# A two-layer hybrid decoder step on one core: two heads' compressed values at once, the first norm's factors turned by themselves, and four pieces of work at other places

## What was changed

The last drive of layer 0 goes from job 11 to job 12; the second gate tile of job 14 goes to job 16; the squares of the first row tile of layer 1 go from job 13 to job 12. The compressed-value products of two pairs of heads are issued together, into `bankO` and `bankY`, and odd pairs then use `bankY`. The transposes of the per-layer input rows go from inside the output projection to the place before it. The rows of `g_attn` get a semaphore and a transpose of their own at the start, and the other parameters are turned after the last input tile.

```diff
-STEPS_AT = ((3, 5, 6, 7, 8, 9, 10, 11), (3, 4, 5, 6, 7, 8, 9, 10))
+STEPS_AT = ((3, 5, 6, 7, 8, 9, 10, 12), (3, 4, 5, 6, 7, 8, 9, 10))
+SQUARES_AT = ((13, 13), (12, 13))
...
-ACT_PRO, DVE_PRO = 4, 5
+ACT_PRO, DVE_PRO = 4, 6
...
+        g_in = sem("g_in")
...
             def params_turned(L, dve_bank):
-                pe.wait_ge(params_in, L * 128 + 128)
+                pe.wait_ge(params_in, L * 128 + 112)
...
             def prologue(L, act_bank, dve_bank, next_chunk, mm):
                 pe.wait_ge(ident_in, 32)
+                pe.wait_ge(g_in, 16)
+                pe.transpose(dve_bank()[:, 0:KD], prm_rows[0:KD, :], ident[0:KD, 0:KD]).then_inc(dve_ready, 1)
                 pe.wait_ge(x_in, 32)
                 for k in range(KD):
                     if k == 2:
                         pe.wait_ge(x1_in, 16)
-                    if k == 6:
-                        params_turned(0, dve_bank)
...
+                params_turned(0, dve_bank)
...
                     if jobs in GATES_AT[L]:
-                        gates(2)
+                        gates(1 if jobs == 14 else 2)
+                    if jobs == 16 and 14 in GATES_AT[L]:
+                        gates(1)
...
                     pe.wait_ge(act_freed, probs_turned(L, 4 * c + 3))
                     pe.wait_ge(o_taken, L * 5 + c + 2)
-                    o = [bankO[64 * g:64 * g + 64, :] for g in range(KV)]
+                    if c % 2 == 0:
+                        for j, y in enumerate((bankO, bankY)):
+                            for g in range(KV):
+                                a = 64 * j + 32 * g
+                                pe.matmul(y[64 * g:64 * g + 64, 0:SEQ], vprompt[a:a + NCMP, HD * g:HD * g + HD], pcmp[a:a + NCMP, SEQ * (c // 2):SEQ * (c // 2) + SEQ],
+                                          start=True, stop=False, skip_group_check=True)
+                    o = [(bankO, bankY)[c % 2][64 * g:64 * g + 64, :] for g in range(KV)]
                     pt = turned[c % 2]
-                    for g in range(KV):
-                        a = 64 * (c % 2) + 32 * g
-                        pe.matmul(o[g][:, 0:SEQ], vprompt[a:a + NCMP, HD * g:HD * g + HD], pcmp[a:a + NCMP, SEQ * (c // 2):SEQ * (c // 2) + SEQ],
-                                  start=True, stop=False, skip_group_check=True)
...
+                pe.wait_ge(ple_in, L * 32 + 32)
+                for k in range(2):
+                    bank = act_bank()
+                    for t in range(2):
+                        pe.transpose(bank[:, P * t:P * t + P], p_rows[:, t, P * k:P * k + P], ident)
+                    pe.transpose(bank[:, SEQ:NT], p_rows[0:NB, 2, P * k:P * k + P], ident[0:NB, 0:NB]).then_inc(act_ready, 1)
                 pe.wait_ge(merged, L * KD + KD)
                 for i in range(4):
                     columns(256, 2, sg[:, 0], KD, dve_bank, dve_ready)
-                    if i == 2:
-                        pe.wait_ge(ple_in, L * 32 + 32)
...
# ScalarE: prologue, squares, and where the turned input rows are copied
             for k in range(0, KD, 2):
                 fn(hT[:, k, :], take(0)[:, 0:NT]).then_inc(act_freed, 1)
-                if k == 6:
-                    steps(0)
             squares(0, 0, hg_ready, lambda k: k + 1)
+            steps(0)
...
-                    if jobs == 13:
-                        z_squares(0)
-                        z_squares(1)
+                    for t in range(2):
+                        if jobs == SQUARES_AT[L][t]:
+                            z_squares(t)
...
+                for k in range(2):
+                    fn(pT[:, k, :], take(base)[:, 0:NT]).then_inc(act_freed, 1)
...
-                squares(L, 1, dve_freed, lambda k: dve_jobs(L, "w_o", k + 1), range(6))
-                for k in range(2):
-                    fn(pT[:, k, :], take(base)[:, 0:NT]).then_inc(act_freed, 1)
-                squares(L, 1, dve_freed, lambda k: dve_jobs(L, "w_o", k + 1), range(6, KD))
+                squares(L, 1, dve_freed, lambda k: dve_jobs(L, "w_o", k + 1))
...
# VectorE: prologue
-            x_tile(1)
-            x_tile(3)
-            x_tile(5)
+            dve.tensor_copy(prm2[:, 0, 0:KD], take(0)[:, 0:KD]).then_inc(dve_freed, 1)
+            for k in range(1, KD, 2):
+                x_tile(k)
+                dve.wait_ge(act_freed, (k + 1) // 2)
+                dve.wait_ge(dve_freed, n[0])
+                gained(0, 0, k - 1)
+                gained(0, 0, k)
             prep_steps(0)
             prep_params(0, 0)
-            for k in range(KD):
-                if k == 6:
-                    x_tile(7)
-                if k % 2 == 0:
-                    dve.wait_ge(act_freed, k // 2 + 1)
-                elif k == 7:
-                    dve.wait_ge(dve_freed, n[0])
-                gained(0, 0, k)
```

More of the change, by code:

```diff
@@ L133, in params_taken @@
 def params_taken(L):
-    return 4 if L == 0 else dve_jobs(L - 1, "down", DOWN_PREP[0] + 1 + 1)
+    return 6 if L == 0 else dve_jobs(L - 1, "down", DOWN_PREP[0] + 1 + 1)
 def direct_taken(L):
@@ L144, in qkv_jobs @@
 def qkv_jobs(L, j):
-    return min(j + 1, JOBS) + max(0, j + 1 - LAG[L]) + 4 * (j >= U_AT) + 4 * (L == 0 and j >= B_AT[0]) + 2 * sum(g <= j for g in GATES_AT[L])
+    return min(j + 1, JOBS) + max(0, j + 1 - LAG[L]) + 4 * (j >= U_AT) + 4 * (L == 0 and j >= B_AT[0]) + sum(2 - (g == 14) for g in GATES_AT[L] if g <= j) + (14 in GATES_AT[L] and j >= 16)
 def caches_turned(L, s):
@@ L1288, in small_parameters @@
                 for j, g in enumerate(("g_attn", "g_ffn", "g_ple")):
-                    load(prm_rows[KD * j:KD * j + KD, :], A[g].rearrange("l (k p) -> (l k) p", p=P)[ds(L * KD, KD), :], params_in)
+                    load(prm_rows[KD * j:KD * j + KD, :], A[g].rearrange("l (k p) -> (l k) p", p=P)[ds(L * KD, KD), :], g_in if L + j == 0 else params_in)
                 for e in range(2):
@@ L1533, in _ @@
                         act_.wait_ge(o_ready, L * 5 + c + 1)
-                        fn(aT[:, c - 1, 0:SEQ], bankO[:, 0:SEQ]).then_inc(o_taken, 1)
+                        fn(aT[:, c - 1, 0:SEQ], (bankO, bankY)[(c - 1) % 2][:, 0:SEQ]).then_inc(o_taken, 1)
                 act_.wait_ge(o_ready, L * 5 + 5)
-                fn(aT[:, 3, 0:SEQ], bankO[:, 0:SEQ]).then_inc(o_taken, 1)
+                fn(aT[:, 3, 0:SEQ], bankY[:, 0:SEQ]).then_inc(o_taken, 1)
                 for o in range(KD):
@@ L1637, in prep_steps @@
             def prep_steps(L):
-                dve.wait_ge(params_in, L * 128 + 128)
+                dve.wait_ge(params_in, L * 128 + 112)
                 dve.tensor_copy(ssm_rows[:, 2, :].rearrange("p (g n) -> p g n", g=2),
```

## What the kernel has to compute

```python
xn = rmsnorm(h, g_attn)
z = xn @ w_in             # queries, three K/V pairs, branch gates, S5 input, two merge gates
# attention: compressed, selected and window branch, 8 heads in 2 groups, head_dim 64
o = bg[..., 0:1] * o_cmp + bg[..., 1:2] * o_sel + bg[..., 2:3] * o_win
a_out = o @ w_a
y, hr, hi = ssm_scan(u, h0_re, h0_im, a_re, a_im, log_dt, b_re, b_im, c_re, c_im, d_skip)
yg = gelu(y);  b_out = (yg @ w_glu1) * sigmoid(yg @ w_glu2)
h = h + (sigmoid(ga) * a_out + sigmoid(gb) * b_out) @ w_o
gp, val = split(rmsnorm(h, g_ffn) @ w_up)
h = h + (gelu(causal_conv3(gp)) * val) @ w_down
h = h + sigmoid(rmsnorm(h, g_ple) @ w_ple_gate) * (p_l @ w_ple)
```

## Baseline

| what | before |
|---|---|
| median of three runs | 1146.32 us |
| the profiled execution's own time | 1147.32 us |
| span of the profile | 1145.5 us |
| TensorE matmul busy | 1102.2 us (96%) |
| VectorE busy | 475.7 us (42%) |
| ScalarE busy | 288.5 us (25%) |
| GpSimd busy | 167.9 us (15%) |
| chain of waits, by engine | PE 87%, DVE 8%, ACT 2% |
| mean DMA rate | 142 GB/s |

### Profiler output for the unedited kernel

The page is one execution under the profiler, slowest core; times in us unless marked ns, Lnnn a source line. Parts: engine busy times, 40 slices in busy tenths (PEclk is TensorE's granted clock), DMA queues, the critical chain, the costliest instruction groups (busy, mean ns, idle before and its releaser), DMA issues.

```text
span 1145.5 us, 16866 instructions
## 1 busy us (share of the span) xinstructions
PE 1102.2 (96%) x6494; PEld 910.7 (80%) x6494; DVE 475.7 (42%) x1200; ACT 288.5 (25%) x931; POOL 167.9 (15%) x290
## 2 busy tenths in 40 slices
PE   7998999999999999999999989999999999999996
PEld 5886776688888888888888768767888888888885
DVE  5998606623432222252435864463324222210032
ACT  4444424501111111110334462352112111100021
POOL 4763321003000000105003523010000000010000
PEclk9999999999999999999999989999999999999998
DMA  9653583146555554444645458322455555444441
GB/s 242 187 154 87 164 251 96 37 148 148 154 150 149 149 149 115 133 127 146 198 144 160 111 151 267 95 92 75 145 147 145 149 148 147 125 115 145 134 147 38
DMA packets 240833, 162.27 MB, mean 142 GB/s; under 512 B 25708, under 2 KB 234848, under 8 KB 240674
## 3 DMA queue, kind: packets, MB, share of 16 engines
q1 hardware_dynamic: 230946, 145.50, 44.1%
q0 software_dynamic: 5056, 13.50, 4.1%
q10 hardware_dynamic: 4752, 2.20, 0.8%
HBM read 157.94 MB, written 7.58 MB: 144 GB/s over the span
## 4 chain that ended last, share of the span: by engine, by line
PE 87%; DVE 8%; ACT 2%; issue 1%; DMA 0%; SPq 0%; DVEq 0%; ACTq 0%
PE bank_act L704 41%; PE bank_dve L704 37%; DVE kT L1828 2%; PE bank_dve L1017 1%; PE bank_act L1092 1%; DVE pcw L1835 1%; PE bank_o L1107 1%; DVE Sf L1817 1%; DVE vpast L1831 1%; DVE vpast L1825 1%; PE bank_o L1059 1%; DVE Sf L1832 1%; PE bank_act L893 0%; DMA R<-in_x_prompt_dram 0%; ACT L1251 0%
## 5 line engine op out<-in xcount | busy, mean ns | idle before, releaser
L704 PE MATMUL bank_act<-xn,ring 128*128 128x264 f32 x1568 | 368.1, 392 | 3.4 <-DVE xn L1792 1.8
L704 PEld LDWEIGHTS bank_act<-xn,ring 128*128 128x128 f32 x1568 | 299.7, 193 | 60.5 <-issue 7.0
L704 PE MATMUL bank_dve<-R,ring 128*128 128x264 f32 x704 | 157.6, 386 | 0.0
L704 PE MATMUL bank_dve<-xn,ring 128*128 128x264 f32 x672 | 156.4, 386 | 0.0
L704 PEld LDWEIGHTS bank_dve<-R,ring 128*128 128x128 f32 x704 | 133.5, 190 | 22.4
L704 PEld LDWEIGHTS bank_dve<-xn,ring 128*128 128x128 f32 x672 | 127.8, 190 | 21.7
L2012 DVE TENSOR_SCALAR PT<-GX,PT 128x264 f32<-128x264 f32 x44 | 18.3, 417 | 200.2 <-ACT GX L1251 200.2
L1251 ACT ACTIVATE GX<-bank_act 128x264 f32<-128x264 f32 x44 | 17.2, 391 | 269.0 <-PE bank_act L704 269.0
L653 POOL DMA_DIRECT2D out_dram<-kall x2 | 1.1, 548 | 446.1 <-ACT kall L1251 446.1
L1251 ACT ACTIVATE xn<-hT 128x264 f32<-128x264 f32 x32 | 13.5, 423 | 205.3 <-DVE hT L2031 150.5
L1251 ACT ACTIVATE PT<-bank_act 128x10 f32<-128x10 f32 (+4 forms) x94 | 29.5, 314 | 127.8 <-PE bank_act L704 123.8
(11 more groups left out here) (377 smaller groups left out, 1356.9 us busy)
## 6 DMA issues: line engine op xcount, KB each, us to landing
ring<-in_w_up_dram SPq DMA_DIRECT2D x88, 512.0 KB, 5.1
ring<-in_w_in_dram SPq DMA_DIRECT2D x28, 1024.0 KB, 6.2
ring<-in_w_down_dram SPq DMA_DIRECT2D x32, 704.0 KB, 4.5
ring<-in_w_glu_dram SPq DMA_DIRECT2D x16, 512.0 KB, 4.4
ring<-in_w_o_dram SPq DMA_DIRECT2D x8, 1024.0 KB, 5.1
ring<-in_w_ple_gate_dram SPq DMA_DIRECT2D x8, 1024.0 KB, 5.1
PT<-in_cache_cmp_dram SPq DMA_DIRECT2D x64, 64.0 KB, 2.5
ring<-in_w_a_dram SPq DMA_DIRECT2D x8, 512.0 KB, 6.9
```

Source lines behind the costliest of these rows:

```text
L704: ins = pe.matmul(out, lhsT, rhs, start=(k == 0), stop=(k == nk - 1))
```

## Forecast, written ahead of the run

The prediction took TensorE to bound the kernel and summed -6.5 - 1.5 - 1.8 - 1.6 + 1.0 = -10.4 us, so 1136 us, range 1131.5 to 1140.

## On the chip

The kernel now needs 1.4% less time.

The changed kernel takes 1131.02 us (median of four runs, 1130.22 to 1131.71) beside 1146.66 us before (four runs, 1145.83 to 1148.28): ratio 0.9861, 95% interval 0.9847 to 0.9876, so 15.6 us less. The profiled execution took 1130.22 us (span 1128.4 us) after and 1147.32 us (span 1145.5 us) before; this pair differs by 17.1 us, 1.5 us more than the medians. The surplus lies in the prologue, as the run of the prologue alone shows.

The account below looks back on a forecast made before the run.

Parts of the forecast that it names:

- What bounds the kernel: Whole kernel: TensorE, busy 96% of the span; only its work, its idle time and slow products after idle time count.
- Layer 0's last round: Last input projection round, layer 0: later drive fills 4.89 us idle, moved gate tile covers about half the tail's; -6.5 us.
- Layer 1's squares a job earlier: Layer 1: squares a round earlier shorten ScalarE's chain about 1.0 us, before a 1.54 us wait and slow group; -1.5 us.
- Small input rows turned ahead of the output projection: Before each layer's output projection: turning these rows fits in the 1.07 us idle there; -0.9 us a layer, -1.8 in all.
- Compressed values of two pairs of heads at once: Head parts: if two heads' products on different row groups overlap, 0.4 us goes per pair of heads; -1.6 us in all.
- The prologue: Kernel start: parameter rows turned last, first projection starts 0.7 us later, perhaps with slow products for longer; +1.0 us.
- an extra wait of job 0 for the parameters: Prologue: first projection waits for parameter rows, turned behind VectorE's seventh-tile work and 0.70 us copy; starts 0.7 us later.
- The strongest way to the other side: Last cache page and head probabilities move no earlier, filled idle time returns as waits; ends at 1147.5 us; slower given 0.02.

## Afterwards

### Why the direction was right and the size was not

The main cause of the gain is layer 0's last input round. With only the last drive of the recurrence put behind job 12 (a job is eight products) and the second gate tile put behind the cache pages, the kernel took 1135.8 us beside 1146.5 us, 10.7 of the 15.6 us. TensorE had stood idle for 4.89 us ahead of that drive, waiting for VectorE to free two banks, while the products of job 12 needed nothing of it.

What bounds the kernel: the prediction said that TensorE does, and that only its work, its idle time and the slow products after idle time count. That held, with one exception told below, products that were slow without idle time just before them. TensorE was 97% busy after, every stage that moved did so on TensorE's timeline, and the whole stretch from behind layer 0's output projection to layer 1's last round moved by 0.01 us.

Layer 0's last round, forecast -6.5 us: this is the step that failed, by its size. The two moves alone measured -10.7 us; between the traces of before and after, 8.7 us lie in the round and 1.7 us behind it. In the round, idle time fell by 6.0 us, and the products became faster by 2.7 us with as many columns as before: the drive's from 1.28 to 0.73 us, job 12 from 5.00 to 3.94 us, and the two gate tiles at the tail from 8.43 to 7.36 us. The forecast had these lengths in its rows. The 4.89 us, half of the 2.66 us of idle pieces at the tail, 0.96 us for job 12 and 1.07 us for the gate tiles add up to 8.25 us, and it took 6.5 us without giving a reason for the lower figure.

The other 1.7 us came from a place that the forecast left out, a gate tile in the score part of layer 0 (the attention scores, behind the input projection), some 50 us later: 5.52 us before and 3.83 us after. The granted clock over its six microseconds was 0.72 before (partly at 1.2 GHz instead of 2.4) and 1.00 after, while TensorE was busy throughout; just ahead of it stood products 64 rows deep and 15 columns wide. The tile was slow (5.2 to 5.5 us) in all five traces of kernels in which one or both of the two moves were missing, and fast in both traces of kernels that had the two. So its slowness goes with the last round, but that it needs both moves is not shown. There is one trace of each kernel. With the drive's move alone, the traced execution took 1141.5 us with the slow tile; two others took 1137.7 and 1138.5 us at a mean granted clock of 0.993 instead of 0.991, which is room for a tile that was not slow. By what path the last round acts on that tile stays open.

Behind the 4.89 us of idle time the granted clock stood at 0.50, which is 1.2 GHz, from 98 to 101 us, and was back at 1.00 from 102 us on; with the wait filled it was 1.00 throughout. The Trainium skill ("TensorE: Matmul & The Clock Gate", Part 1: The HAM clock gate) describes these two levels and says that the clock is set by how busy the engine has lately been. The traces agree with the levels and, for the idle time, with that reason; at the tile in the score part the clock fell while the rows show the engine busy.

The two moves are not additive in the traces. Up to the end of the score part the drive's move alone gave 6.6 us, the gate tile's alone 1.1 us, and both together 10.4 us. The gate tile's move made the tail's tiles fast (7.36 us), but job 12, behind the wait that stayed, took 6.13 us instead of 5.00, and the tile of the score part stayed slow. By the medians the three are 7.2, 0.9 and 10.7 us. The 0.9 us can't be told from nothing (ratio 0.9996, 0.9987 to 1.0005), and the four executions with the drive alone lie between 1137.7 and 1141.5 us, so that the 3.5 us which the gate tile's move gave on top is a rough figure.

Layer 1's squares a job earlier, forecast -1.5 us: -1.97 us between the traces, 1.0 us of it less waiting and 1.0 us faster products (10.06 to 9.04 us). The size was nearly right. But the wait of 1.54 us that the forecast looked at stayed as it was. The one that shrank stands 4.4 us earlier: TensorE waited there 1.50 us for ScalarE to be done with `z`, and 0.31 us after the change.

Small input rows turned ahead of the output projection, forecast -0.9 us a layer: -1.09 us in each. They fit in the idle time, which in layer 0 fell from 1.07 to 0.18 us.

Compressed values of two pairs of heads at once, forecast -0.8 us a layer: -0.55 us. The overlap was better than forecast. The forecast priced a row of four instructions, which it called four products; they are the two products of one pair. Eight instructions took the 0.59 us that four had taken, so 0.58 us went per two pairs, 1.2 us a layer. But half came back as a new wait: 0.56 us for VectorE's probabilities ahead of a transpose that had not waited before.

The three parts just told were not run one by one; their sizes are read between the traces, each at its place. Made alone together, they gave 5.1 us (ratio 0.9951, 0.9932 to 0.9969), where the terms between the traces say 5.3.

The prologue, forecast +1.0 us: neither seen nor excluded. Alone it measured 1.0004 times the kernel before (0.9995 to 1.0013), which is anything from 0.6 us less to 1.5 us more. The trace pair had it at -1.43 us, which lies outside that interval and was the execution, not the order: job 0 started between 13.55 and 15.01 us, and its second half took 1.89 to 3.04 us, under either order. The step that the forecast had behind this, an extra wait of job 0 for the parameters, is there but smaller than its 0.7 us. From the start of the fifth input tile to job 0 it is 5.30 and 5.44 us with the new order, and 5.05 us in four of five traces with the old one; in the fifth, at 5.66 us, a parameter transfer landed late.

The strongest way to the other side was that the last cache page and the heads' probabilities would give the idle time back. The pages gave nothing back: their waits in layer 0 are 0.46 and 1.08 us, where they were 0.34 and 1.12 us. The probabilities did, by the 0.56 us a layer told above.

Adding up: the forecast was 5.2 us short. By the terms between the traces, 2.2 us of that lie in the last round, 1.7 us in the tile of the score part, 1.0 us in the price of the prologue that did not show in the total, 0.5 us in layer 1's squares and 0.4 us in the small rows, while the heads gave 0.5 us less than forecast. The measured 1131.0 us lies just outside the range of 1131.5 to 1140, by 0.5 us, which is less than any of the three larger terms.

### What to carry to other kernels

When a wait of the bounding engine is filled, price it as idle time plus the slow products behind it, and add what the rows say instead of rounding it down. Then look for slow products of the same shape further on: here the two clock losses were worth 4.4 of 10.7 us. A move that shows nothing alone can be worth something beside another: the gate tile's gave 0.9 us alone, within the noise, and about 3.5 us after the drive's. Where the executions of one kernel differ by 2 us or more along with their mean granted clock, one trace shows one of the cases. A difference of 1 to 2 us in one pair of traces where a first transfer lands is that execution's, until the part is run alone.

### What the runs showed of the hardware

The granted clock can fall while TensorE is busy. In the kernel before, TensorE was busy without a break from 174 us on, behind many small products. The clock was 1.00 until 176 us and 0.50 soon after:

```profile
175.00:176.00 1.00, 1.00 (x12) 0.68 (x11) 0.86 (x5) 1.00 (x6) 0.00 (x0) 1.00 0.00 0
...
177.00:178.00 1.00, 1.00 (x3) 0.78 (x3) 0.84 (x7) 0.49 (x3) 0.00 (x0) 0.50 0.02 8
```

Behind the same small products the kernel after has 1.00 over the whole of 164 to 170 us.

How long job 12 (eight products of 280 columns, two instructions each) stayed slow behind the same 4.89 us of idle time differed from kernel to kernel: it took 5.00, 5.11, 6.13 and 6.31 us. With 6.13 and 6.31 us the gate tiles at the tail were fast (7.36 us); with 5.00 and 5.11 us they were slow (8.43 and 8.48 us). So the two losses partly stand for each other; what decides between them stays open.

In the prologue the records show a granted clock of 1.00 although products ran at half their later rate (eight instructions of 256 columns in 3.78 us, later in 1.89): there the length of the products is the better witness.

Products of 15 rows on four row groups, two on each half of the columns, overlap fully: 0.59 us for eight instructions, 0.58 us for four. The Trainium skill ("TensorE: Matmul & The Clock Gate", Part 3: Packing small matmuls) says that products on different row groups run at the same time; these rows agree.
